# Decoder layer: outer sums of a twice-applied Strassen projection taken from PSUM, and split token blocks read back from DRAM

**Trace summary.** The page is one execution under the profiler, slowest core; times in us unless marked ns, Lnnn a source line. Parts: engine busy times, 40 slices in busy tenths (PEclk is TensorE's granted clock), DMA queues, the critical chain, the costliest instruction groups (busy, mean ns, idle before and its releaser), DMA issues. The chain is left out here.

```text
span 4961.6 us, 94607 instructions
## 1 busy us (share of the span) xinstructions
PE 4515.1 (91%) x28462; PEld 4126.1 (83%) x28463; DVE 3637.3 (73%) x5643; ACT 2498.3 (50%) x4567; POOL 1239.8 (25%) x696
## 2 busy tenths in 40 slices
PE   5778778768778999999999999999999999999998
PEld 4667667657666887887889999999999999999998
DVE  7999999999996996344567777777666666656564
ACT  4334434334335884222236667666655555555554
POOL 3554554563553330001221001111011010111100
PEclk7889989889889999999999999999999999999999
DMA  7223233233134544435447777776676665756565
GB/s 269 74 96 138 73 115 122 71 118 125 62 108 177 190 171 183 149 131 178 141 146 217 218 224 224 223 215 203 205 206 186 203 206 180 209 175 204 176 189 139
DMA packets 573894, 823.40 MB, mean 166 GB/s; under 512 B 52928, under 2 KB 498880, under 8 KB 567680
## 3 DMA queue, kind: packets, MB, share of 16 engines
q1 hardware_dynamic: 548976, 743.18, 45.4%
q0 software_dynamic: 24720, 77.67, 6.9%
HBM read 663.61 MB, written 157.09 MB: 165 GB/s over the span
## 5 line engine op out<-in xcount | busy, mean ns | idle before, releaser
L3075 DVE TENSOR_TENSOR e_wlo<-e_raw,e_whi 128x512 fp32r<-128x512 f32 x1548 | 1046.4, 687 | 389.7 <-ACT e_whi L2942 366.9
L2942 ACT CAST e_whi<-e_raw 128x512 fp32r<-128x512 f32 x1548 | 949.0, 649 | 25.3 <-issue 10.8
L919 PE MATMUL p_acc<-p_hi,p_ahi 128*128 128x464 f32 x1568 | 633.4, 404 | 354.1 <-issue 338.3
L919 PEld LDWEIGHTS p_acc<-p_hi,p_ahi 128*128 128x128 f32 x1568 | 321.1, 205 | 433.0 <-issue 393.8
L3233 PE MATMUL e_acc<-e_x_both,e_whi 128*128 128x264 f32 (+6 forms) x2176 | 640.7, 294 | 0.0
L3235 PE MATMUL e_acc<-e_x_both,e_whi 128*128 128x264 f32 (+6 forms) x2176 | 637.8, 293 | 0.0
L3234 PE MATMUL e_acc<-e_x_both,e_wlo 128*128 128x264 f32 (+6 forms) x2176 | 637.7, 293 | 0.0
L920 PE MATMUL p_acc<-p_lo,p_ahi 128*128 128x464 f32 x1568 | 621.6, 396 | 0.0
L921 PE MATMUL p_acc<-p_hi,p_alo 128*128 128x464 f32 x1568 | 618.6, 394 | 0.0
L3233 PE MATMUL e_acc<-e_ahi,e_whi 128*128 128x264 f32 (+11 forms) x2048 | 594.1, 290 | 0.4 <-DVE e_alo L3120 0.4
L3235 PE MATMUL e_acc<-e_alo,e_whi 128*128 128x264 f32 (+11 forms) x2048 | 584.3, 285 | 0.0
(11 more groups left out here) (418 smaller groups left out, 9709.3 us busy)
## 6 DMA issues: line engine op xcount, KB each, us to landing
e_raw<-in_w_up SPq DMA_DIRECT2D x1036, 256.0 KB
e_raw<-in_w_down SPq DMA_DIRECT2D x512, 256.0 KB
z<-p_unit SPq DMA_DIRECT2D x64, 928.0 KB, 4.0
p_sub<-a SPq DMA_DIRECT2D x108, 512.0 KB, 3.7
b_gates<-z SPq DMA_DIRECT2D x16, 1536.0 KB
oT<-x_oT SPq DMA_DIRECT2D x16, 1024.0 KB, 9.6
b_raw<-oT SPq DMA_DIRECT2D x15, 1024.0 KB
x_z<-z SPq DMA_DIRECT2D x16, 896.0 KB
```

Of the source, the lines that this page charges most:

```text
L919: pe.matmul(out, a_hi[:, at], hi[:, k, :], start=opens and k == 0, stop=False, skip_group_check=chained)
L2942: act.copy(held(w_hi, u), loaded(u)).then_inc(hi_made.sem, 1)
L3075: dve.tensor_tensor(held(w_lo, u), loaded(u), held(w_hi, u).bitcast(F32), ALU.subtract).then_inc(lo_made.sem, 1)
```

**Old kernel.**

| | before |
|---|---|
| time, median of 3 (lowest to highest) | 4966.23 us (4965.54 to 4966.24) |
| profiled execution: time / span | 4963.81 us / 4961.6 us |
| granted TensorE clock, mean | 0.959 |
| TensorE busy | 4515.1 us (91%) |
| VectorE busy | 3637.3 us (73%) |
| ScalarE busy | 2498.3 us (50%) |
| GpSimd busy | 1239.8 us (25%) |
| HBM read / written | 663.61 MB / 157.09 MB |
| matmuls of the projection (L919, L920, L921) | 3 x 1568, first at 66.8 us, last at 1514.7 us |

**Reference program.**

```python
D_MODEL = 1024; SEQ = 2048
IN_WIDTH = sum(IN_SIZES)                      # 7424
...
h = rms_norm(x, mix_norm_w[l])                # (1, 2048, 1024), float32
z = h @ w_in[l]                               # (1, 2048, 7424), the product of this case
sq, sk, sv, rq, rk, rv, rg, mq, zg = split_cols(z, IN_SIZES)
...
merged = (gates[:, :, 0] * (o_swa @ w_br_swa[l]) + gates[:, :, 1] * (o_ret @ w_br_ret[l])
          + gates[:, :, 2] * (o_mem @ w_br_mem[l]))
x = x + merged @ w_out[l]
...
x = x + routed_experts(h2, w_router[l], b_router[l], w_up[l], b_up[l], w_down[l], b_down[l])
```

**Patch.**

- The outer sums leave GpSimd. Where a result opens (the first of the inner products that belong to it), VectorE adds the PSUM half to the result of an earlier outer product and writes the sum (`before`, `held`); ScalarE copies from PSUM only in P1 and P5 (8 rounds of 49). P5 has two more full-size VectorE adds for each of four results (`fold`).
- In the first column group the split token blocks (high and low, 1 MB in a round) are also stored to DRAM (`a_split`). In the three later groups they are loaded from there, four rounds ahead, into five buffers; no token sums, casts or subtractions are made there, by any engine.
- Results are stored to `z` from `a`, `unit` and `b` rather than from five rotating units.

```diff
+    def by_scalar(n):
+        o, j = divmod(n, PRODUCTS)
+        return o % PRODUCTS in (P1, P5) and j in (Q1, Q6, Q5, Q4)
...
+        def held(o, x):
+
+            return (inputs.a, inputs.unit, inputs.a, inputs.b, inputs.unit, inputs.a, inputs.b)[o % PRODUCTS][x]
+
+        def before(o, x):
+
+            return (None, inputs.a, inputs.a, inputs.a, None, inputs.a, inputs.b)[o % PRODUCTS][x]
...
+            def store_pair(n):
+                sp.wait_ge(a_hi_made.sem, n + 1)
+                sp.wait_ge(a_lo_made.sem, n + 1)
+                sp.dma_start(io["a_split"][n], inputs.pairs[n % PAIRS][:].bitcast(F32)).then_inc(pair_out[n % PAIRS].sem, 16)
+
+            def load_pair(n):
+                m = n - SPLITS
+                i = Steps.pair(n)
+                if m >= LATER_PAIRS:
+                    sp.wait_ge(summed.sem, summed.after(n - LATER_PAIRS, H))
+                elif i < PAIRS:
+                    last = (SPLITS - 1 - i) // PAIRS * PAIRS + i
+                    sp.wait_ge(summed.sem, summed.after(last, H))
+                    sp.wait_ge(pair_out[i].sem, 16 * (last // PAIRS + 1))
+                else:
+                    sp.wait_ge(a_lo_made.sem, SPLITS)
+                m %= SPLITS
+                sp.wait_ge(pair_out[m % PAIRS].sem, 16 * (m // PAIRS + 1))
+                sp.dma_start(inputs.pairs[i][:].bitcast(F32), io["a_split"][m]).then_inc(pair_in[i].sem, 16)
...
+            for n in range(ROUNDS):
+                o, j = Steps.split(n)
                 g, outer = divmod(o, PRODUCTS)
-                more = o + 1 < OUTER
-                if o > 0 and Steps.stores(o - 1):
-                    store(o - 1, C12)
-                if more:
-                    sp.wait_ge(a_lo_made.sem, Steps.product(o, Q6) + 1)
-                    sp.wait_ge(s_made[S4].sem, o + 1)
-                    load_sub(o + 1, 0)
-                    sp.wait_ge(a_lo_made.sem, Steps.product(o, Q5) + 1)
-                    load_sub(o + 1, 2)
-                if o > 0 and Steps.stores(o - 1):
-                    store(o - 1, C21)
-                if more:
-                    sp.wait_ge(a_lo_made.sem, Steps.product(o, Q7) + 1)
-                    load_sub(o + 1, 3)
-                if o == 0:
+                if n < SPLITS:
+                    store_pair(n)
+                if SPLITS - 2 <= n < SPLITS:
+                    for m in ((0,), (1, 2, 3))[n - SPLITS + 2]:
+                        load_pair(SPLITS + m)
+                elif n >= SPLITS and n + 4 < ROUNDS:
+                    load_pair(n + 4)
...
-                wait_stationary(act, o, j)
-                act.copy(inputs.a_hi[n % 2][:], stationary(o, j)).then_inc(a_hi_made.sem, 1)
+                if n < SPLITS:
+                    wait_stationary(act, o, j)
+                    if n >= PAIRS:
+                        act.wait_ge(pair_out[n % PAIRS].sem, 16 * (n // PAIRS))
+                    act.copy(inputs.pairs[n % PAIRS][:, 0, :], stationary(o, j)).then_inc(a_hi_made.sem, 1)
...
-                dve.wait_ge(a_hi_made.sem, n + 1)
-                dve.tensor_tensor(inputs.a_lo[n % 2][:], stationary(o, j), inputs.a_hi[n % 2][:].bitcast(F32),
-                                  ALU.subtract).then_inc(a_lo_made.sem, 1)
+                if n < SPLITS:
+                    dve.wait_ge(a_hi_made.sem, n + 1)
+                    dve.tensor_tensor(inputs.pairs[n % PAIRS][:, 1, :], stationary(o, j),
+                                      inputs.pairs[n % PAIRS][:, 0, :].bitcast(F32), ALU.subtract).then_inc(a_lo_made.sem, 1)
...
+                to = half(held(o, x), h)
+                dve.tensor_tensor(to, half(before(o, x), h) if opens else to, sums(n, h), ALU.add).then_inc(taken_dve.sem, 1)
+
+            def fold(o, x):
+
+                g, unit = o // PRODUCTS, inputs.unit[x]
+                last = Steps.product(o, Steps.second(x))
+                scalar = Steps.by_scalar(last)
+                dve.wait_ge((taken_act if scalar else taken_dve).sem, Steps.taken(last, scalar))
+                dve.wait_ge(taken_dve.sem, Steps.taken(Steps.product(o - 1, Steps.second(x)), False))
+                dve.tensor_tensor(inputs.a[x][:], inputs.a[x][:], unit[:], ALU.add).then_inc(folded[x].sem, 1)
+                dve.wait_ge(folded[x].sem, folded[x].after(g, 1))
+                dve.tensor_tensor(unit[:], unit[:], inputs.b[x][:], ALU.add).then_inc(folded[x].sem, 1)
...
-            def combine_s(o):
-
-                a11, a12, a21, a22, x = slots(o)
-                wait_sub(dve, o, 0)
-                wait_sub(dve, o, 2)
-                dve.wait_ge(a_lo_made.sem, Steps.product(o - 1, Q3) + 1)
-                dve.tensor_tensor(sub(x), sub(a11), sub(a21), ALU.subtract).then_inc(s_made[S3].sem, 1)
-                wait_sub(dve, o, 3)
-                dve.wait_ge(s_made[S3].sem, o + 1)
-                dve.tensor_tensor(sub(a21), sub(a21), sub(a22), ALU.add).then_inc(s_made[S1].sem, 1)
...
+                if n > 1 and before_last % PRODUCTS == P5 and j2 in (Q2, Q7, Q3, Q4):
+                    fold(before_last, OF[j2])
...
-            def combine(o, x):
-                g, outer = divmod(o, PRODUCTS)
-                if outer == P1:
-                    return
-                if x == C21:
-                    pool.wait_ge(taken_act.sem, Steps.taken(Steps.product(o, Q4), True))
-                else:
-                    j = {C11: Q2, C22: Q7, C12: Q3}[x]
-                    pool.wait_ge(taken_dve.sem, Steps.taken(Steps.product(o, j), False))
-                done, new = combined[x], unit(o, x)
-                pool.wait_ge(done.sem, Steps.combined(o - 1))
-                a, b = inputs.a[x], inputs.b[x]
-                if outer == P2:
-
-                    if x == C21:
-                        pool.wait_ge(taken_act.sem, Steps.taken(Steps.product(o - 1, Q4), True))
-                    pool.tensor_tensor(new[:], new[:], a[:], ALU.add).then_inc(done.sem, 1)
-                elif outer == P6:
-                    pool.tensor_tensor(a[:], a[:], new[:], ALU.add).then_inc(done.sem, 1)
-                elif outer == P7:
-                    pool.tensor_tensor(b[:], a[:], new[:], ALU.add).then_inc(done.sem, 1)
-                elif outer == P5:
-                    pool.tensor_tensor(a[:], a[:], new[:], ALU.add).then_inc(done.sem, 1)
-                    pool.wait_ge(done.sem, Steps.combined(o) - 1)
-                    pool.tensor_tensor(new[:], new[:], b[:], ALU.add).then_inc(done.sem, 1)
...
+            for o in range(PRODUCTS):
+                combine_s(o, S4)
+                if o + 1 < PRODUCTS:
                     combine_s(o + 1, S3)
                     combine_s(o + 1, S1)
-                combine(o, C22)
-                if o + 1 < OUTER:
                     combine_s(o + 1, S2)
...
-                pe.wait_ge(a_lo_made.sem, n + 1)
-                hi, lo, a_hi, a_lo = inputs.w_hi[n % 2], inputs.w_lo[n % 2], inputs.a_hi[n % 2], inputs.a_lo[n % 2]
+                i = Steps.pair(n)
+                if n < SPLITS:
+                    pe.wait_ge(a_lo_made.sem, n + 1)
+                else:
+                    pe.wait_ge(pair_in[i].sem, 16 * ((n - SPLITS) // LATER_PAIRS + 1))
+                hi, lo, pair = inputs.w_hi[n % 2], inputs.w_lo[n % 2], inputs.pairs[i]
...
+    io["a_split"] = scratch("a_split", (PRODUCTS * PRODUCTS, P, 2, SUB))
```

More of the change, by code:

```diff
@@ L137 @@
 SUB = QUADS * 2 * P
-HELD_UNITS = 5
+PAIRS = 3
+LATER_PAIRS = 5
 OUTER = PRODUCTS * GROUPS
@@ L160, in by_scalar, with second, first, pair @@
     @staticmethod
-    def by_scalar(j):
-        return j in (Q1, Q6, Q5, Q4)
+    def by_scalar(n):
+        o, j = divmod(n, PRODUCTS)
+        return o % PRODUCTS in (P1, P5) and j in (Q1, Q6, Q5, Q4)
     @staticmethod
     def taken(n, scalar):
-        o, j = divmod(n, PRODUCTS)
-        per = 4 if scalar else 3
-        return 2 * (o * per + sum(1 for i in range(j + 1) if Steps.by_scalar(i) == scalar))
+        whole, rest = divmod(n + 1, PRODUCTS * PRODUCTS)
+        every = sum(1 for i in range(PRODUCTS * PRODUCTS) if Steps.by_scalar(i) == scalar)
+        return 2 * (whole * every + sum(1 for i in range(rest) if Steps.by_scalar(i) == scalar))
     @staticmethod
-    def combined(o):
-        g, outer = divmod(o, PRODUCTS)
-        return PRODUCTS * g + (0, 1, 2, 3, 5, 6, 7)[outer]
+    def second(x):
+        return (Q2, Q3, Q7, Q4)[x]
     @staticmethod
-    def stores(o):
-        return o % PRODUCTS in (P2, P5, P3, P4)
+    def first(x):
+        return (Q1, Q6, Q5, Q4)[x]
     @staticmethod
[L182 to L200, removed]
+    def pair(n):
+        if n < PRODUCTS * PRODUCTS:
+            return n % PAIRS
+        return (1, 2, 3, 4, 0)[(n - PRODUCTS * PRODUCTS) % LATER_PAIRS]
 class Memory:
@@ L211, in __init__ @@
         self.loaded = Signal(sems, nc, "m_loaded", 32)
-        self.z_out = [Signal(sems, nc, f"p_z_out{u}", 16) for u in range(HELD_UNITS)]
```

(187 more changed lines are left out.)

18 lines of the change are left out of this document (9 added, 9 removed).

**After the run.** New time over old: 0.9223, so faster.

| | before | after |
|---|---|---|
| time, median (lowest to highest), 4 runs each | 4965.89 us (4965.24 to 4966.24) | 4580.40 us (4577.01 to 4582.47) |
| ratio, 95% interval | | 0.9223 (0.9207 to 0.9239) |
| span of the profiled execution | 4961.6 us | 4578.4 us |
| before the projection's first matmul | 66.8 us | 67.0 us |
| first column group, 49 rounds | 366.4 us | 310.5 us |

The kernel is 385.5 us faster. The group times are read from the trace as the starts of every 24th matmul of the projection: 55.9 us come from the first group and 323.2 us from the three others.

What follows compares the result with a forecast made beforehand. VectorE, inflated by GpSimd, was taken to bound the projection, and TensorE after the change. Savings of 255 us in the later groups and 45 us in the first gave 4966 - 300 = about 4665 us, range 4610 to 4750.

Steps and rivals of the forecast that it cites:

- VectorE under GpSimd sets the pace before: Projection before: VectorE, busy 282.8 of 300 us, sets the pace; GpSimd inflates its weight subtraction from 1.11 to 4.27 us.
- TensorE becomes the limit: Three later groups: VectorE needs 4.3 us a round, TensorE's floor is 24 x 0.207 = 4.97 us, so TensorE limits.
- The round before, 7.14 us: Projection before, 700 to 1000 us: 1008 matmuls are 42 rounds of 24, 7.14 us a round.
- The round after, 5.4 us, with 0.4 us for uneven rounds: Later groups: uneven rounds of 6.6 to 7.5 us VectorE work add about 0.4 us on the mean, giving 5.4 us.
- The first group, 7.9 to 7.0 us a round, 45 us: First column group: token sums stay on GpSimd, outer sums move to VectorE; 7.9 becomes 7.0 us a round, 45 us saved.
- Other stages unchanged: Stages other than the projection should not move.
- 147 x 1.75: Three later groups: 147 rounds each 1.75 us shorter, given as 255 us saved.
- DMA just under TensorE's round: Later groups: 1.5 MB a round at 342 GB/s takes 4.4 us; if slower, rounds 6 us and about 4755 us.
- The feared jam of stores and loads in one queue: Stored results and pair loads in one queue hold each other up: rounds over 7.5 us, about 5020 us; slower 0.03.

Runs made afterwards that it cites:

- the idle sums: Changed kernel, with GpSimd in groups 2 to 4 adding a spare 128x1856 bf16 tile to itself where the kernel before had outer sums; 4674.7 us.

**Why the prediction had the direction and mechanism right and the size too small.**

**The main cause.** The change gains because VectorE's subtractions no longer lie under GpSimd's sums. Under them the two subtractions ahead of a round took 5.1 us each instead of 1.1 and 1.2, and TensorE stood still for up to 8.2 us. Cutting GpSimd's sums out of the kernel before, with all VectorE and ScalarE work kept, brought groups 2 to 4 (the three later column groups, 147 rounds) from 1082.3 to 756.2 us; the change itself brought them to 759.1 us. Putting sums back on GpSimd that nothing waits for cost the changed kernel 94 us, and a VectorE subtraction or sum with two SBUF operands that began under such a sum did not end before it.

**VectorE under GpSimd sets the pace before** (predicted): right. In the kernel before, cutting GpSimd's outer sums alone gave 284 of the 326 us, and cutting its token sums as well the other 42 us.

**TensorE becomes the limit** (predicted floor 24 x 0.207 = 4.97 us): right. Rounds without a stall take 5.04 us, and 45 or 46 of the 49 rounds of a late group are within 0.1 us of that. The two matmul starts that were quoted for the floor lie 0.21 us apart, and 24 x 0.21 is 5.04 us; 0.207 us was a little low.

**The round before, 7.14 us**: mis-sized. It came from one window, 700 to 1000 us, which held the most matmuls of the three full windows of the stage. Over all 147 rounds the mean is 7.36 us. That is 147 x 0.22 = 32 us of gain that the sum left out.

**The round after, 5.4 us, with 0.4 us for uneven rounds**: this step failed. The prediction put VectorE's mean work at 4.3 us a round, which is near the 4.1 us measured, and then added 0.4 us for the rounds in which VectorE has 6.6 to 7.5 us of work. The measured round is 5.16 us, 0.12 us over the matmuls, which leaves out another 147 x 0.24 = 35 us. In the outer products P2, P6 and P7 VectorE has one such round each (6.6 us by the prediction's count), and TensorE's rounds stay at 5.04 to 5.07 us. The subtractions for the low part of the weights, one a round, show how, here at the end of P2 in group 3:

```profile
682.45 1.13 DVE L732 TENSOR_TENSOR p_lo<-p_t,p_hi 128x928 fp32r<-128x928 f32 x1 [1.86 <-ACT p_hi L689]
...
688.66 1.12 DVE L732 TENSOR_TENSOR p_lo<-p_wb,p_hi 128x928 fp32r<-128x928 f32 x1
...
692.91 1.12 DVE L732 TENSOR_TENSOR p_lo<-p_t,p_hi 128x928 fp32r<-128x928 f32 x1
```

The second comes 6.2 us after the first, the third only 4.3 us later: VectorE falls behind in one round and catches up in the next. Only a long run of work shows. That run is made by the full-size adds of P5 (the folds), three of which VectorE makes around the start of P3. There it has over 7.2 us of work in three rounds on end, and three of TensorE's rounds take 6.7 to 7.4 us. In the three groups these nine rounds make 17 of the 18 us that the 759.1 us hold above 147 rounds of 5.04 us. VectorE's timeline after, in group 2:

```profile
557.91 1.12 DVE L732 TENSOR_TENSOR p_lo<-p_wc,p_hi 128x928 fp32r<-128x928 f32 x1
558.95 1.11 DVE L762 TENSOR_TENSOR p_a<-p_a,p_acc 128x928 f32<-128x928 f32 x1
559.98 2.08 DVE L771 TENSOR_TENSOR p_a<-p_a,p_unit 128x1856 f32<-128x1856 f32 x1
562.10 2.09 DVE L773 TENSOR_TENSOR p_unit<-p_unit,p_b 128x1856 f32<-128x1856 f32 x1
564.10 1.12 DVE L790 TENSOR_TENSOR p_t<-p_wc,p_t 128x928 f32<-128x928 f32 x1
565.14 1.12 DVE L732 TENSOR_TENSOR p_lo<-p_t,p_hi 128x928 fp32r<-128x928 f32 x1
```

From 550.67 to 577.7 us VectorE has no gap. The low part of the weights at 557.91 is followed by the next only at 565.14 us, 7.2 us later, and TensorE waits for it, as its own timeline says:

```profile
566.31 0.48 PE L910 MATMUL p_acc<-p_hi,p_pair 128*128 128x464 f32 x1 [1.54 <-DVE p_lo L732]
```

A further run says the same: with one more subtraction of 1.2 us on VectorE in every round of the changed kernel, GpSimd idle, a round took 0.21 us more.

**The first group, 7.9 to 7.0 us a round, 45 us**: mis-sized. Over all 49 rounds of the group the mean went from 7.48 to 6.34 us; the gain was 55.9 us (366.4 to 310.5 us), 11 us more.

**Other stages unchanged**: 3446.1 to 3441.8 us, 4 us more gain. The terms missed, 32 + 35 + 11 + 4 = 82 us, are the distance from 4665 to 4580 us but for 3 us. (147 x 1.75 is 257 us and not the 255 us of the prediction's sum, which changes little.)

**DMA just under TensorE's round** (predicted 1.5 MB in 4.4 us): right that it would not limit. From 450 to 1050 us the engines moved 285 GB/s at a share of 0.78, 1.46 MB in a round of 5.14 us, so they were busy for 4.0 us of it. The feared jam of stores and loads in one queue did not come in the later groups, where 45 or 46 rounds of 49 run at the matmuls' pace. In the first group it shows once, at the start of P2, where ScalarE waits for a load of token sub-blocks:

```profile
126.07 1.04 ACT L694 CAST p_pair<-p_sub 128x1024 fp32r<-128x1024 f32 x1 [18.28 <-DMA p_sub<-a]
```

Before, this wait was 11.3 us. The first round of P2 took 21.9 us, against 14.9 us before and 14.9 us with the outer sums taken from PSUM and no split blocks stored.

**What each half is worth.** Taking the outer sums from PSUM alone gave 4685.8 us, reading the split blocks from DRAM alone 4703.6 us, both 4580.4 us. In groups 2 to 4 they save 212, 270 and together 323 us. The halves in part remove the same loss. The first group took 366.4 us before, 375.3 us with the DRAM blocks alone, 305.8 us with the outer sums alone and 310.5 us with both: its gain belongs to the outer sums, and storing the split blocks costs it some us.

**What to carry to other kernels.**

When an engine's instruction has a median far above its minimum in the same shape, look at what runs on the other engines at that moment before counting its work: here one and the same subtraction took 1.11 or 5.1 us. Work is not free on GpSimd just because GpSimd has idle time: a sum that VectorE makes in 2.1 us held up VectorE's operations with two SBUF operands for as long as it ran on GpSimd, 4.65 us on the mean. Charge uneven rounds by runs of work that outlast the buffering, not round by round, and take the time of a round from the whole stage.

**What the runs showed of the hardware.**

- A sum on GpSimd holds up VectorE's operations with two SBUF operands until it ends, also where VectorE does not wait for the sum by a semaphore and the tiles differ: with the idle sums, 51 such operations of 128x928 ended 0.98 to 0.99 us after the sum they began under (one kind took 3.32 us on the mean instead of 1.12). Adds with a PSUM operand under such a sum took 1.11 to 1.12 us.
- The hold-up goes both ways. In the kernel before, a GpSimd sum of 128x1856 that began while VectorE was in an operation with two SBUF operands took 4.9 to 5.1 us, the others 4.1 to 4.2 us; the mean of about 4.65 us is a mixture of both.
- After a standstill of 8.2 us TensorE was granted 0.50 of its clock, so that 5.2 us held 14 matmuls instead of 24: the stall was paid for a second time. With the stalls gone the granted clock from 450 to 1050 us rose from 0.90 to 0.99.
- The idle sums of 128x1856 in bf16 took 3.64 us on the mean, 3.28 us where VectorE was in no such operation.
